# Two row sums and one panel split moved in a block stack: the order of small steps between long TensorE stages

### Which function is being tuned?

```python
def _rmsnorm(x, g):
    xf = x.astype(jnp.float32)
    y = xf * lax.rsqrt(jnp.mean(xf * xf, axis=-1, keepdims=True) + RMS_EPS)
    return (y * g.astype(jnp.float32)).astype(x.dtype)
...
    # first_block, layer 1
    hn = _rmsnorm(x, norm1[i])
    proj = h @ w_in                       # RWKV projection
    z, q_mem = proj[..., :RW_SHIFT], proj[..., RW_SHIFT:]
    z_prev = jnp.pad(z, ((0, 0), (1, 0), (0, 0)))[:, :-1]
    z = z + (z_prev - z) * mu
    r, k, v, zw, za, zg = _split(z, [MIX_WIDTH] * 3 + [DECAY_LORA, ICLR_LORA, GATE_LORA])
    w_log = -jax.nn.softplus(-(w0 + jnp.tanh(zw) @ w2)) - 0.5
    a = jax.nn.sigmoid(a0 + za @ a2)
    g = jax.nn.sigmoid(zg) @ g2
...
    x = x + _swiglu(_rmsnorm(x, norm2[i]), w_ffn_in[i], w_ffn_out[i])
...
    # second_block
    proj = hn @ w_in                      # hybrid mixer, hn = rmsnorm(h, norm_mix_g[l])
...
    m = rmsnorm(mem, g_mem)               # memory cross attention
    k = (m @ w_k.astype(m.dtype))
    v = (m @ w_v.astype(m.dtype))
```

### Which lines change?

It has three parts. In the RWKV projection two tiles are begun instead of three, and the row sums stand between the first and the second part of their products. In the second layer's output pairs the memory's row sums move from ahead of the first pair's last panel to between the first pair and the second; ScalarE's root moves behind its copy of the first pair's first bank, and TensorE's wait for the root from the start of the second pair to the first use of bank 4, which the new bank order of odd pairs makes the third bank begun. Ahead of the root of the hybrid mixer's norm, ScalarE and VectorE split one weight panel more (the fourth).

```diff
-            b_ = [4, 6, 7, 5] if pr % 2 else [(ts[0].n + i) % NBANK for i in range(4)]
+            b_ = [6, 7, 4, 5] if pr % 2 else [(ts[0].n + i) % NBANK for i in range(4)]
...
-            def gemm_ahead(jobs, nm, ks=6):
+            def gemm_ahead(jobs, nm, ks=6, between=None):
 
                 for cut in (slice(0, 3 * ks), slice(3 * ks, None)):
+                    if cut.stop is None and between is not None:
+                        row_sums(between)
...
                     if pr["n"] == 1 and f is ffn[1]:
+                        row_sums(mem2_norm)
                         read_out(pe, mem2_tiles)
-                        pe.wait_ge(d_root, mem2_norm["r"] + 1)
...
+                        if b == x3 and b not in begun_banks and pr["n"] == 1 and f is ffn[1]:
+                            pe.wait_ge(d_root, mem2_norm["r"] + 1)
...
-                        if ends and pr["n"] == 0 and f is ffn[1]:
-                            row_sums(mem2_norm)
...
-            gemm_ahead(rw_jobs[0:3], n1b)
-            row_sums(n1b)
-            gemm(rw_jobs[3:], then={i - 3: lambda i=i: rw_pieces(i) for i in range(3, len(rw_jobs))})
+            gemm_ahead(rw_jobs[0:2], n1b, between=n1b)
+            gemm(rw_jobs[2:], then={i - 2: lambda i=i: rw_pieces(i) for i in range(2, len(rw_jobs))})
...
-                        if i == 1 and pr["n"] == 0 and f is ffn[1]:
-                            root(mem2_norm).then_inc(d_root, 1)
...
                     A(pair_t[:, 0:2, :], sets(bank[pr["banks"][0]][:]), ACT.Copy).then_inc(first_copied, 1)
+                    if f is ffn[1] and pr["n"] == 0:
+                        root(mem2_norm).then_inc(d_root, 1)
...
             m = z_jobs[0][0].split
-            split_to(splits_until(m + AHEAD, m))
+            split_to(splits_until(m + AHEAD + 1, m))
```

### What did one profiled run look like?

How to read it: one execution, slowest core, us unless ns; L and a number is a source line. 1 busy time by engine, 2 the same in 40 slices (tenths; PEclk the granted TensorE clock), 3 DMA queues, 4 the chain that set the end, 5 groups by cost and what they waited for, 6 DMA issues and landing times.

```text
span 2192.5 us, 38163 instructions
## 1 busy us (share of the span) xinstructions
PE 2062.0 (94%) x16287; PEld 1212.1 (55%) x16409; DVE 1297.3 (59%) x1956; ACT 880.8 (40%) x1384; POOL 279.5 (13%) x343
## 2 busy tenths in 40 slices
PE   7998889999999898899999999999998989999998
PEld 3666554444587343689844445885465435444444
DVE  4875755555698357665545656985646465655221
ACT  4334764333344674332243233644345435223122
POOL 2321331000001010222210000111011122000000
PEclk9999999999999999999999999999999999999999
DMA  6451003333234311000033332443410021332220
GB/s 150 125 154 40 2 1 97 108 104 96 64 115 133 93 57 59 22 23 4 4 89 104 96 110 78 122 115 97 135 58 20 20 77 59 101 111 96 99 93 39
DMA packets 238797, 173.75 MB, mean 79 GB/s; under 512 B 21568, under 2 KB 225540, under 8 KB 238628
## 3 DMA queue, kind: packets, MB, share of 16 engines
q1 hardware_dynamic: 237722, 170.34, 26.3%
q10 hardware_dynamic: 906, 0.96, 0.2%
HBM read 169.18 MB, written 2.10 MB: 78 GB/s over the span
## 4 chain that ended last, share of the span: by engine, by line
PE 74%; DVE 13%; ACT 7%; issue 5%; DMA 0%; POOL 0%; ACTq 0%; DVEq 0%; SPq 0%; POOLq 0%
PE banks L1229 43%; PE banks L1333 8%; PE banks L1611 5%; PE banks L1296 4%; DVE w_lo L2503 2%; ACT w_hi L1903 2%; PE banks L1387 1%; PE banks L1270 1%; PE banks L1623 1%; PE banks L1407 1%; PE banks L1365 1%; PE banks L1801 1%; PE banks L1348 1%; ACT arena L2005 1%; PE banks L1723 1%
## 5 line engine op out<-in xcount | busy, mean ns | idle before, releaser
L1229 PE MATMUL banks<-arena,w_hi 128*128 128x512 bf16 (+3 forms) x2099 | 613.9, 373 | 9.6 <-DVE arena L2522 5.3
L2503 DVE TENSOR_TENSOR w_lo<-wring,w_hi 128x2048 bf16<-128x2048 f32 (+5 forms) x210 | 401.8, 1916 | 310.3 <-ACT w_hi L1903 307.8
L1903 ACT ACTIVATE w_hi<-wring 128x2048 f16<-128x2048 f32 (+5 forms) x210 | 331.7, 1585 | 370.0 <-PE banks L1229 152.3
L1229 PE MATMUL banks<-arena,w_lo 128*128 128x512 f16 (+1 forms) x1080 | 403.3, 373 | 3.2
L1229 PEld LDWEIGHTS banks<-arena,w_hi 128*128 128x128 f16 x2160 | 210.9, 98 | 255.8 <-DVE arena L2522 8.2
L1077 POOL TENSOR_TENSOR arena<-arena,ntmp 128x512 f32<-128x512 f32 (+1 forms) x79 | 103.2, 1306 | 1227.6 <-ACT ntmp L1933 1221.7
L1229 PE MATMUL banks<-h_hi,w_hi 128*128 128x512 f16 x528 | 201.7, 382 | 11.0 <-DVE w_lo L2503 5.6
L1296 PE MATMUL banks<-arena,w_hi 128*128 128x256 f16 x1232 | 204.0, 274 | 2.6 <-DVE w_lo L2503 2.4
L1229 PE MATMUL banks<-h_hi,w_lo 128*128 128x512 f16 x528 | 201.4, 381 | 2.0 <-issue 0.2
L1229 PE MATMUL banks<-h_lo,w_hi 128*128 128x512 bf16 x493 | 188.2, 382 | 0.0
L1229 PEld LDWEIGHTS banks<-arena,w_lo 128*128 128x128 bf16 x1080 | 105.8, 98 | 121.1 <-issue 1.1
(11 more groups left out here) (436 smaller groups left out, 3129.7 us busy)
## 6 DMA issues: line engine op xcount, KB each, us to landing
wring<-in_w_ffn_in SPq DMA_DIRECT2D x88, 512.0 KB, 4.7
wring<-in_w_ff SPq DMA_DIRECT2D x32, 1024.0 KB, 5.2
wring<-in_w_ffn_out SPq DMA_DIRECT2D x64, 256.0 KB, 3.8
wring<-in_rw_w_in SPq DMA_DIRECT2D x11, 1024.0 KB, 5.3
wring<-in_w_in SPq DMA_DIRECT2D x11, 1024.0 KB, 5.2
wring<-in_nsa_w_in SPq DMA_DIRECT2D x7, 1024.0 KB, 6.4
wring<-in_w_ffn_out SPq DMA_DIRECT2D x32, 192.0 KB, 3.0
wring<-in_w_mem_kv SPq DMA_DIRECT2D x4, 1024.0 KB, 5.3
```

Source lines behind the costliest of these rows:

```text
L1229: last = mm(v, p[0], p[1], start=(i == 0), stop=(i == len(prods) - 1))
L1903: A(hi, raw, ACT.Copy).then_inc(split_hi, 1)
L2503: V.tensor_tensor(lo_, raw, hi, ALU.subtract).then_inc(split_lo, 1)
```

### How long did it take before?

| what | before |
|---|---|
| time, median of 3 runs | 2187.98 us (2187.33 to 2189.6) |
| the profiled execution's own time | 2194.27 us |
| its span | 2192.5 us |
| TensorE busy | 2062.0 us, 94% |
| VectorE busy | 1297.3 us, 59% |
| ScalarE busy | 880.8 us, 40% |
| GpSimd busy | 279.5 us, 13% |
| chain that ended last | TensorE 74%, VectorE 13%, ScalarE 7%, issue 5% |

### Did it help?

Run time went down by 0.5%.

| what | before | after |
|---|---|---|
| time, median of 5 runs each, side by side | 2187.98 us (2187.33 to 2191.73) | 2177.57 us (2177.47 to 2182.17) |
| ratio | 1 | 0.995, 95% interval 0.9937 to 0.9963 |
| span of the profiled execution | 2192.5 us | 2175.8 us |

A forecast was written before the change was run, and what follows sets the result against it. TensorE, busy 94% of the span, was taken as the bound, so only its gaps and order matter. RWKV projection -5.2 us, memory row sums about 0, fourth panel about 0: sum -5.2 us, giving 2182.8 us, range 2180.0 to 2186.3.

The forecast's parts named there:

- The first step: RWKV projection: row sums start 8 us earlier, so ScalarE's chain ends near 727.4, ahead of TensorE at 729.96.
- the price of that wait: RWKV projection: TensorE's 5.45 us wait for ScalarE's sigmoid chain goes, about -5.2 us.
- the other side: Memory norm: longer idle costs TensorE clock, root late; first wait only changes releaser; 2190 us. Slower got 0.06.
- The memory norm as a whole: Memory row sums, the second place: losses and gains there together about 0.
- Its parts: Memory norm: 1.62 us wait goes, TensorE idles in one piece until 1382.72, row sums move behind the pair: +1.0 us.
- the 1.36 us wait of the second pair: Memory norm, at 1411.43: ScalarE prepares the next pair about 1.3 us earlier, which eats this wait.
- The root: Memory norm: TensorE loses up to 0.5 us at the bank that waits for ScalarE's root.
- The fourth panel split ahead of the hybrid mixer's root: Hybrid mixer: split is free in ScalarE's idle time, but the 3.39 us wait is for evictions behind the root: about 0.

### Why was the prediction right about the wait and wrong about its price?

The main cause of the 10.4 us: in the kernel before, TensorE waited 5.45 us at the RWKV projection for inputs of the low-rank products, and then worked 9.3 us at half clock. With the row sums 8 us earlier the wait is gone (5.5 us) and with it the slow stretch (4.4 us). The RWKV part of the change alone gave 11.1 us; all the rest without it gave 1.0 us, with an interval that includes zero.

- The first step was right: with two tiles begun and the row sums between their parts, the chain behind the sums moves up by 8 us and ends before TensorE needs it. The chain was to end near 727.4 and ended at 727.16; TensorE was to come at 729.96 and came at 729.54; the sums were to start at 705.3 after a wait of perhaps 0.2 us and started at 704.97 with none to speak of.
- The step that failed is the price of that wait: "the 5.45 us wait goes: about -5.2 us". An idle stretch of TensorE also costs what its clock loses behind it. The sum counted the wait (5.5 us measured) and left out the 4.4 us of the slow stretch. The row was in front of the reader: eight low-rank products in 6.08 us, on which the prediction read only the bracket with the wait. Eight products of the same shape stand 13 us later in the same trace, at 748.87, and took 3.24 us there at full clock, so the loss could be read in advance.
- That the idle time caused the half clock is shown by the run that filled the wait with 24 unused matmuls and changed nothing else: the products started as late as ever, the granted clock stayed at 1.00 instead of 0.50, and 3.45 us were gained in that stretch. The Trainium skill, page "TensorE: Matmul & The Clock Gate", section "What's actually happening", puts it as "the default state is throttled, and activity releases the throttle"; the traces agree, 1.00 with the filler and 0.50 without.
- The prediction named the clock, but only on the other side: as a danger at the memory norm, whose row sums move behind the first pair of output tiles and leave one longer idle stretch ahead of the pair's last panel. That danger was real and small. The granted clock had been at half for some 3.4 us behind the two shorter waits before, and was at half for 5.7 us behind the one of 3.27 us. By the start of the second pair the changed kernel had lost some 2 us there, 1.1 us in the panel and 0.8 us for the sums now behind it. The second pair gave 1.8 us back and the memory projections another 1.4 us.
- The memory norm as a whole was put at about 0 and came out at about 1 us of gain, too small for the timed runs to confirm. Its parts came as said: one wait of 3.27 us in place of two, and the 1.36 us wait of the second pair gone. The root made TensorE wait nowhere. What the prediction did not foresee is the wait for VectorE at the memory projections, 1.24 us before and 0.19 us after. Counted from the work ahead of the norm, VectorE came there 1.3 us earlier than before, and that is the gain. With the RWKV part put back VectorE was earlier by the same 1.3 us, but TensorE had spent only some 3.4 us at half clock, was itself 1.3 us earlier, and so waited 1.25 us.
- The fourth panel split ahead of the hybrid mixer's root was put at 0, and the 3.39 us wait behind that root is still 3.39 us.

Why two tiles and not three: with the sums moved between the parts but three tiles still begun, the sums start at 709.79, the wait is 1.80 us, and a slow stretch is still there. That kernel gained 4.8 us. Beginning one tile less took away the last 1.80 us of the wait and, with it, the slow stretch: the RWKV part with two tiles gained 11.1 us.

### What carries over to other kernels?

Price an idle stretch of TensorE as the wait plus the slow matmuls behind it: read the granted clock in the stretch after the wait, and compare the length of one matmul there with the same shape elsewhere. That second part counts in full only where no later wait swallows it (the last section has a case). A wait that is shortened but not closed may keep much of that second cost, so it pays to move its start far enough to close it. Before moving work in front of a wait, look at what ends it last: at the memory norm the sums stood between two waits, and taking them out merged the two.

### What did the runs show of the hardware that was not expected?

A short wait can cost the clock, and a longer one may not. With three tiles begun and the row sums between their parts, TensorE was idle for 1.80 us and then worked 6.8 us at half clock, from 1.2 us behind the wait on. At the hybrid mixer's projection the wait is 3.4 us in all six kernels, and behind it the clock stayed at 1.00 in three profiles and fell in the other three. The stretches of the kernel before, the wait and the matmuls after it:

```profile
1521.00:1524.30 3.30, 0.00 (x0) 0.00 (x0) 3.27 (x7) 1.74 (x2) 0.00 (x0) 1.00 0.00 0
1524.30:1528.00 3.70, 3.67 (x17) 1.68 (x18) 1.86 (x2) 2.43 (x2) 0.00 (x0) 1.00 0.00 0
```

And of the changed kernel with its RWKV part put back to the old order, its wait and its stretches:

```profile
1523.16 0.61 PE L1229 MATMUL banks<-h_hi,w_hi 128*128 128x512 f16 x1 [3.38 <-DVE arena L3110]
```

```profile
1521.00:1524.30 3.30, 1.14 (x3) 0.43 (x4) 3.27 (x8) 1.26 (x2) 0.00 (x0) 0.78 0.00 0
1524.30:1528.00 3.70, 3.70 (x14) 1.51 (x13) 1.99 (x4) 2.97 (x3) 0.00 (x0) 0.73 0.00 0
```

The same wait of 3.4 us left the clock at 1.00 once; the other time some 3.4 us of these 7 us were at half clock, which makes the means of 0.78 and 0.73.

Nor does a slow stretch always cost its own length. At the memory norm, the kernel with only the RWKV part changed has the same two waits as the kernel before, 1.62 and 0.60 us. Before, the clock behind them was 0.53; here it is 1.00:

```profile
1370.80:1374.40 3.60, 3.57 (x33) 3.13 (x34) 3.49 (x5) 2.31 (x5) 0.00 (x0) 1.00 0.02 5
```

TensorE gained 1.6 us on that panel and lost them again within 20 us, in two waits for VectorE that the kernel before does not have:

```profile
1378.35 0.38 PE L1298 MATMUL banks<-arena,w_hi 128*128 128x256 f16 x2 [0.45 <-DVE w_lo L2504]
1388.83 0.39 PE L1298 MATMUL banks<-arena,w_hi 128*128 128x256 f16 x2 [1.16 <-DVE w_lo L2504]
```

So what one wait costs in one profile is an instance, and the sum over a change is known only within some microseconds.
